# HGRN block: a running state of features by values between blocks of tokens, and a diagonal summed over features

**Trace summary.** The page is one execution under the profiler, slowest core; times in us unless marked ns, Lnnn a source line. Parts: engine busy times, 40 slices in busy tenths (PEclk is TensorE's granted clock), DMA queues, the critical chain, the costliest instruction groups (busy, mean ns, idle before and its releaser), DMA issues.

```text
span 1083.1 us, 13983 instructions
## 1 busy us (share of the span) xinstructions
PE 1061.3 (98%) x5474; PEld 849.9 (78%) x5474; DVE 621.6 (57%) x1179; ACT 446.3 (41%) x823; POOL 27.4 (3%) x41
## 2 busy tenths in 40 slices
PE   8999999999999999999999999999999999999997
PEld 7877788888879888888888888889877775666575
DVE  6466655445355666632566653543867774666757
ACT  5344332232345343421334343443445445556640
POOL 0000000000010000000000000200000001000000
PEclk9999999999999999999999999999999999999999
DMA  7421122322331833232232332333111212411012
GB/s 268 159 76 59 60 78 97 97 97 96 121 117 60 315 97 98 89 126 83 89 100 95 100 134 93 117 129 117 59 59 50 87 41 75 179 40 39 21 59 77
DMA packets 29103, 107.06 MB, mean 99 GB/s; under 512 B 3226, under 2 KB 3370, under 8 KB 28400
## 3 DMA queue, kind: packets, MB, share of 16 engines
q1 hardware_dynamic: 24864, 86.13, 23.9%
q0 software_dynamic: 4032, 19.96, 5.3%
q10 hardware_dynamic: 144, 0.10, 0.0%
HBM read 101.44 MB, written 7.36 MB: 100 GB/s over the span
## 4 chain that ended last, share of the span: by engine, by line
PE 92%; DVE 4%; ACT 2%; issue 1%; DMA 1%; SPq 0%; DVEq 0%; ACTq 0%
PE ps L715 26%; PE ps L717 25%; PE ps L716 25%; PE ps L1102 2%; PE ps L1136 2%; PE ps L997 2%; PE ps L1119 1%; PE ps L861 1%; PE ps L834 1%; PE ps L846 1%; PE ps L1069 1%; PE ps L1034 1%; PE ps L986 1%; PE ps L731 1%; DMA XT<-xt 1%
## 5 line engine op out<-in xcount | busy, mean ns | idle before, releaser
L715 PE MATMUL ps<-XH,whi 128*128 128x512 f32 (+1 forms) x864 | 337.3, 390 | 2.7 <-DVE XL L1553 2.7
L717 PE MATMUL ps<-XH,wlo 128*128 128x512 f32 (+1 forms) x864 | 327.4, 379 | 0.0
L716 PE MATMUL ps<-XL,whi 128*128 128x512 f32 (+1 forms) x864 | 327.2, 379 | 0.0
L1540 DVE TENSOR_TENSOR wlo<-raw,whi 128x1024 fp32r<-128x1024 f32 (+1 forms) x158 | 189.3, 1204 | 156.6 <-ACT whi L1199 156.1
L715 PEld LDWEIGHTS ps<-XH,whi 128*128 128x128 f32 x864 | 162.9, 189 | 42.7 <-issue 9.8
L1199 ACT CAST whi<-raw 128x1024 fp32r<-128x1024 f32 (+1 forms) x158 | 161.2, 1027 | 83.6 <-PE ps L717 55.9
L717 PEld LDWEIGHTS ps<-XH,wlo 128*128 128x128 f32 x864 | 163.0, 189 | 31.3
L716 PEld LDWEIGHTS ps<-XL,whi 128*128 128x128 f32 x864 | 163.2, 189 | 27.4 <-issue 0.2
L715 PE MATMUL ps<-whi,GH 128*128 128x512 f32 x176 | 68.8, 391 | 0.0
L716 PE MATMUL ps<-wlo,GH 128*128 128x512 f32 x176 | 68.5, 389 | 0.0
L717 PE MATMUL ps<-whi,GL 128*128 128x512 f32 x176 | 68.5, 389 | 0.0
(11 more groups left out here) (282 smaller groups left out, 1345.1 us busy)
## 6 DMA issues: line engine op xcount, KB each, us to landing
raw<-wp SPq DMA_DIRECT2D x150, 512.0 KB, 3.5
vec_dram<-row_dram POOLq DMA_DIRECT2D x1, 3072.0 KB, 12.8
H<-x POOLq DMA_DIRECT2D x1, 2048.0 KB, 8.1
x_dram<-H POOLq DMA_DIRECT2D x1, 2048.0 KB, 7.7
A<-w1c POOLq DMA_DIRECT2D x2, 1024.0 KB, 6.4
A<-x_dram POOLq DMA_DIRECT2D x1, 2048.0 KB, 12.9
y<-A SPq DMA_DIRECT2D x8, 256.0 KB, 2.0
raw<-wp SPq DMA_DIRECT2D x4, 402.0 KB, 4.7
```

The source lines that it names most:

```text
L715: self.e.matmul(o, ah, bh, start=start, stop=False)
L716: self.e.matmul(o, ah, bl, start=False, stop=False)
L717: return self.e.matmul(o, al, bh, start=False, stop=stop)
L1540: self.e.tensor_tensor(wlo[BUF[i]][:, 0:w], raw[i % NR][:, 0:w], whi[BUF[i]][:, 0:w].bitcast(F), ALU.subtract).then_inc(sems["lo"], 1)
```

**Timings so far.**

| | before |
|---|---|
| time, median of 3 runs (lowest to highest) | 1085.46 us (1085.35 to 1085.88) |
| the profiled execution's own time | 1085.15 us |
| its span | 1083.1 us |
| mean granted clock of TensorE, share of full speed | 0.998 |
| TensorE busy | 1061.3 us (98%) |
| VectorE busy | 621.6 us (57%) |
| ScalarE busy | 446.3 us (41%) |
| TensorE's share of the chain of work that ended last | 92% |

**Computes.**

```python
def step(state, inp):
    qx, kx, lf, vx = inp
    b = jnp.cumsum(lf, axis=2)
    diff = b[:, :, :, None, :] - b[:, :, None, :, :]
    decay = jnp.where(causal, jnp.exp(jnp.where(causal, diff, 0.0)), 0.0)
    att = jnp.einsum('bhtd,bhsd,bhtsd->bhts', qx, kx, decay)
    o = att @ vx + jnp.einsum('bhtd,bhde->bhte', qx * jnp.exp(b), state)
    b_last = b[:, :, -1:, :]
    state = (jnp.exp(b_last[:, :, 0, :])[..., None] * state
             + jnp.einsum('bhsd,bhse->bhde', kx * jnp.exp(b_last - b), vx))
    return state, o
```

**Patch.** The scores between blocks go. In their place the decayed keys `K1` of the first three blocks are turned by a transpose into `KT`, and three products of `KT` with the values give the contribution of each block to a state of 128 features by 128 values (two heads; the mask `BLK1` clears the squares between heads, and the factor 16 cancels its value of 1/16). VectorE runs the recurrence over the blocks with the decay of a whole block (`DEX`), and `h_pv` adds the product of the state with the decayed queries `Q1` for blocks 1 to 3. The diagonal becomes a product `QK` of q and k on VectorE, summed over the features of each head by a matmul whose moving side is two columns of `BLK1`, and spread over the identity. `h_prep` of the first two levels moves one stage ahead. The rest of the seven levels is as before.

```diff
             en.h_start(p)
             yield
             en.h_q1(p)
-            en.h_diag(p)
-            yield
-            en.h_off(p, 0)
             en.h_prep(p, 0)
             en.h_prep(p, 1)
+            yield
+            en.h_diag(p)
             en.h_mult(p, 0)
             yield
-            en.h_off(p, 1)
+            en.h_state(p, 0)
             yield
+            en.h_state(p, 1)
             for n in range(7):
                 if n + 2 < 7:
                     en.h_prep(p, n + 2)
...
         KL = region(G0 + 5632, 2, S)
         Q1 = region(G0 + 6656, S)
         K1 = region(G0 + 7168, S)
-        K2 = region(G0 + 7680, 3, 128)
-        TA = region(G0 + 8064, 2, 1280)
+        QK = region(G0 + 7680, S)
+        TA = region(G0 + 8192, 2, S)
+        KT = region(G0 + 9216, 3, 128)
+        ST = region(G0 + 9600, 3, 128)
         ones = TA[:, 0, 0:128]
 
         SPb = region(0, 2, 1280)
...
                     f.then_inc(sems["zx"], 1)
 
             def h_diag(self, p):
-                q, k = HG[:, p, 0, :], HG[:, p, 1, :]
-                self.wait_ge("hk", p + 1)
-                self.wait_ge("hq", p + 1)
-                for j in range(2):
-                    r = slice(64 * j, 64 * j + 64)
-                    if p:
-                        self.wait_ge("h_ta", 16 * p)
-                        self.wait_ge("h_ln", p)
-                    for c in range(4):
-                        cs = slice(c * 128, c * 128 + 128)
-                        f = self.e.matmul(ps[2 + j][:, cs], k[r, cs], q[r, cs], start=True, stop=True)
-                    f.then_inc(sems["h_dg"], 1)
-
-            def h_off(self, p, half):
-                self.wait_ge("h_qk", 2 * p + 2)
-                self.wait_ge("h_k2", 3 * p + 3)
-                for j in range(2):
-                    r = slice(64 * j, 64 * j + 64)
-                    if half == 0:
-                        self.wait_ge("h_ta", 16 * p + j + 1)
-                    else:
-                        self.wait_ge("h_oc", 4 * p + j + 1)
-                    for m in range(3):
-                        ci, cj = PAIRS[3 * half + m]
-                        ks = K1[r, ci * 128:ci * 128 + 128] if cj == ci + 1 else K2[r, ci if cj == ci + 2 else 2, :]
-                        f = self.e.matmul(ps[2 + j][:, m * 128:m * 128 + 128], ks, Q1[r, cj * 128:cj * 128 + 128],
-                                          start=True, stop=True)
-                    f.then_inc(sems["h_of"], 1)
+                self.wait_ge("h_qk", 3 * p + 1)
+                self.wait_ge("blk1", 3)
+                if p:
+                    self.wait_ge("h_ta", 16 * p)
+                    self.wait_ge("h_ln", p)
+                for c in range(4):
+                    f = self.e.matmul(ps[3][:, 2 * c:2 * c + 2], QK[:, c * 128:c * 128 + 128], BLK1[:, 0:128:64],
+                                      start=True, stop=True)
+                f.then_inc(sems["h_dk"], 1)
+                self.wait_ge("h_qk", 3 * p + 3)
+                for c in range(3):
+                    cs = slice(c * 128, c * 128 + 128)
+                    f = self.e.transpose(ps[2][:, cs], K1[:, cs], ID)
+                f.then_inc(sems["h_dk"], 1)
+
+            def h_state(self, p, step):
+                if step:
+                    return
+                self.wait_ge("h_kc", p + 1)
+                self.wait_ge("h_ta", 16 * p + 2)
+                self.wait_ge("hv", 4)
+                for c in range(3):
+                    f = self.e.matmul(ps[3][:, 128 + c * 128:256 + c * 128], KT[:, c, :], HI[:, c, 128 * p:128 * p + 128],
+                                      start=True, stop=True)
+                f.then_inc(sems["h_kv"], 1)
 
             def h_prod(self, p, n):
                 u, lev = n % 2, 7 * p + n
                 self.wait_ge("h_m", 3 * lev + 3)
-                self.wait_ge("h_oc", 4 * p + 4)
+                self.wait_ge("h_kc", p + 1)
+                if n:
+                    self.wait_ge("h_st", 3 * p + 1)
                 self.wait_ge("h_ta", 16 * p + 2 + 2 * (n - 1))
                 bj = ps[2 + u][:, :].rearrange("p (j q) -> p j q", j=2)
                 for c in range(4):
...
 
             def h_pv(self, p):
                 self.wait_ge("h_ta", 16 * p + 16)
-                self.wait_ge("h_oc", 4 * p + 4)
+                self.wait_ge("h_st", 3 * p + 3)
                 self.wait_ge("hv", 4)
                 self.wait_ge("avv", 4)
                 self.wait_ge("h_ot", p)
...
                         f = self.e.matmul(ps[4][r, ci * 128:ci * 128 + 128], HI[:, ci, h * 64:h * 64 + 64],
                                           TA[:, j, ci * 128:ci * 128 + 128], start=(ci == 0), stop=(ci == 0),
                                           skip_group_check=True)
-                for ci in range(3):
-                    for j in range(2):
-                        r, h = slice(64 * j, 64 * j + 64), 2 * p + j
-                        w = 384 - 128 * ci
-                        f = self.e.matmul(ps[4][r, S - w:S], HI[:, ci, h * 64:h * 64 + 64],
-                                          TA[:, j, OFF_AT[ci]:OFF_AT[ci] + w], start=False, stop=(ci == 2),
-                                          skip_group_check=True)
+                for c in range(1, 4):
+                    cs = slice(c * 128, c * 128 + 128)
+                    f = self.e.matmul(ps[4][:, cs], ST[:, c - 1, :], Q1[:, cs], start=False, stop=(c == 3),
+                                      skip_group_check=True)
                 f.then_inc(sems["h_av"], 1)
 
             def h_norm(self, p):
...
                 b = HG[:, p, 2, :]
                 self.wait_ge("sc", 12)
                 self.wait_ge("h_m", 21 * p)
-                self.e.activation(T1[:, 1, :], b, ACT.Exp).then_inc(sems["h_x"], 1)
-                self.wait_ge("h_d", 3 * p + 1)
-                self.e.activation(T1[:, 0, :], T1[:, 0, :], ACT.Exp).then_inc(sems["h_x"], 1)
-                self.wait_ge("h_d", 3 * p + 3)
-                self.e.activation(DEX[:, 4:7], DEX[:, 0:3], ACT.Exp).then_inc(sems["h_e"], 1)
-
-            def h_off(self, p, half):
-                for j in range(2):
-                    self.wait_ge("h_of", 4 * p + 2 * half + j + 1)
-                    self.wait_ge("h_av", p)
-                    self.e.copy(TA[:, j, 512 + 384 * half:896 + 384 * half], ps[2 + j][:, 0:384]).then_inc(sems["h_oc"], 1)
+                self.e.activation(T1[:, 1, 128:512], b[:, 128:512], ACT.Exp).then_inc(sems["h_x"], 1)
+                self.wait_ge("h_d", 2 * p + 1)
+                self.e.activation(T1[:, 0, 0:384], T1[:, 0, 0:384], ACT.Exp).then_inc(sems["h_x"], 1)
+                self.wait_ge("h_d", 2 * p + 2)
+                self.e.activation(DEX[:, 4:6], DEX[:, 0:2], ACT.Exp).then_inc(sems["h_e"], 1)
+
+            def h_diag(self, p):
+                self.wait_ge("h_dk", 2 * p + 2)
+                self.wait_ge("h_kv", p)
+                self.e.copy(KT, c4(ps[2][:, :])[:, 0:3, :]).then_inc(sems["h_kc"], 1)
 
             def h_prep(self, p, n):
                 lev = 7 * p + n
...
 
             def h_start(self, p):
                 b = HG[:, p, 2, :]
-                tot = c4(b)[:, :, 127:128]
+                tot = c4(b)[:, 0:3, 127:128]
                 self.wait_ge("sc", 12)
-                self.e.tensor_tensor(c4(T1[:, 0, :]), tot.to_broadcast([P, 4, 128]), c4(b),
+                self.e.tensor_tensor(c4(T1[:, 0, :])[:, 0:3, :], tot.to_broadcast([P, 3, 128]), c4(b)[:, 0:3, :],
                                      ALU.subtract).then_inc(sems["h_d"], 1)
-                self.wait_ge("h_k2", 3 * p)
-                self.e.tensor_tensor(DEX[:, 2:3], b[:, 255:256], b[:, 383:384], ALU.add).then_inc(sems["h_d"], 1)
+                self.wait_ge("h_st", 3 * p)
                 self.e.tensor_copy(DEX[:, 0:2], c4(b)[:, 1:3, 127]).then_inc(sems["h_d"], 1)
 
+            def h_q1(self, p):
+                q, k = HG[:, p, 0, :], HG[:, p, 1, :]
+                self.wait_ge("hq", p + 1)
+                self.wait_ge("hk", p + 1)
+                self.wait_ge("h_dk", 2 * p)
+                self.e.tensor_tensor(QK, q, k, ALU.mult).then_inc(sems["h_qk"], 1)
+                self.wait_ge("h_x", 2 * p + 1)
+                self.wait_ge("h_av", p)
+                self.wait_ge("h_rm", p)
+                self.wait_ge("h_ot", p)
+                self.e.tensor_tensor(Q1[:, 128:512], q[:, 128:512], T1[:, 1, 128:512], ALU.mult).then_inc(sems["h_qk"], 1)
+                self.wait_ge("h_x", 2 * p + 2)
+                self.e.tensor_tensor(K1[:, 0:384], k[:, 0:384], T1[:, 0, 0:384], ALU.mult).then_inc(sems["h_qk"], 1)
+
             def h_diag(self, p):
+                eye = ID.rearrange("p (o t) -> p o t", o=1).to_broadcast([P, 4, 128])
                 for j in range(2):
-                    self.wait_ge("h_dg", 2 * p + j + 1)
+                    self.wait_ge("h_dk", 2 * p + 1)
                     self.wait_ge("h_av", p)
                     self.wait_ge("sc", 12)
```

(46 more changed lines are left out.)

**Forecast.** TensorE was taken to bound the kernel, busy 27.90 of 28.00 us in the stretch shown. From 1085.5 us, 10.5 us saved on TensorE and 1.5 us of added waits gave 1076.5 us, range 1073.5 to 1080.5 us.

**Effect.** Run time stayed within half a per cent, down by 0.27%.

| | before | after |
|---|---|---|
| time, median (lowest to highest), 11 runs each | 1085.46 us (1084.8 to 1086.69) | 1082.85 us (1081.16 to 1084.56) |
| ratio, with its 95% interval | | 0.9973 (0.9964 to 0.9982) |
| the profiled execution's own time | 1085.15 us | 1084.56 us |
| its span | 1083.1 us | 1082.6 us |
| mean granted clock of TensorE | 0.998 | 0.994 |

The change is faster by 2.6 us, where 9 us were forecast. The profiled execution of after is the slowest of its eleven. The executions spread with TensorE's mean granted clock: three at 0.997 took 1081.16 to 1081.50 us, one at 0.996 took 1083.37 us, and seven at 0.993 or 0.994 took 1082.38 to 1084.56 us.

A forecast was written before the change was run, and what follows sets the result against it.

The forecast's parts named there:

- TensorE's saving: On TensorE, each pair of heads loses 6.3 us and gains 2.8 us: 3.5 us less, 10.5 us for three pairs.
- the diagonal sums with the transposes: New TensorE work per pair: eight instructions for diagonal sums, 0.5 us (at most 0.8), and three transposes, 0.2 us.
- the values: TensorE's value products after the change: 0.92 us and six more instructions, 1.5 us a pair.
- VectorE's added work: On VectorE, three short products go; a q-k product and three running-state products come: some 0.5 us more a pair.
- VectorE has 4 us to spare in the stretch: Where the change acts, VectorE is busy 23.90 of 28.00 us, leaving about 4 us before it becomes the limit.
- the waits that would come of it: TensorE waits with VectorE 85% busy and the state product queued before the second level: 0.3 to 0.8 us a pair, 1.5 us in all.
- ScalarE, which the prediction said has room: ScalarE copies less after the change and has room; no size was given.
- The strongest way to a slower end: TensorE's in-order queue: transposes await decayed keys, state two evictions; these and later levels cost 5 us a pair, giving 1090 us.

**Why the prediction was wrong.**

It forecast 1076.5 us (1073.5 to 1080.5); the kernel took 1082.85 us. The direction was right, the size was not: 2.6 us were gained where 9 us were forecast.

**The main cause of the measured outcome.** The change takes 9.7 us of work from TensorE, which bounds the kernel, and most of it does not reach the end. In the profiled execution 3.2 us go in the first two pairs of heads, mostly because VectorE was full already; 3.4 us go at the third pair, where a wait grows by 1.6 us and TensorE then runs at half its clock, which costs 1.65 us; and 3.1 us go at 1010 us, where its clock falls again. That execution is the slowest of eleven; the median keeps 2.6 us. Three experiments show the first two losses. With VectorE's work for the state taken away, 1.95 of the 3.2 us came back. With products that nothing uses in the late waits the third pair's products ran at full clock, and the kernel took 1080.17 us against 1085.86 us of before on that chip. With the saved time of each pair put back as idle products, the kernel was 3.1 us slower than before by the ratio, and in its profile almost all of that was lost at the third pair: this cost of the change stays when TensorE has as much to do as before. What makes the clock fall at 1010 us is not shown.

**TensorE's saving, forecast at 10.5 us: near.** It measured 9.7 us. Two terms were short: the diagonal sums with the transposes, forecast at 0.7 us a pair, take 1.09 us, and the values, forecast at 1.5 us, take 1.71 us. VectorE's added work, forecast at 0.5 us a pair, came out so: its busy time went from 621.6 to 623.2 us.

**VectorE has 4 us to spare in the stretch: the step that failed.** The prediction took 23.9 of 28 us busy as room for 4 us, and priced the waits that would come of it at 1.5 us for all three pairs. In the 14 us from 763 to 777 us of before VectorE was busy for 13.53 us, so there was none where TensorE was to become faster. In the first two pairs alone 3.2 us were lost, of which 0.8 us is a wait for ScalarE, which the prediction said has room. With the three state operations, some 1.3 us a pair, taken from VectorE and one copy on ScalarE in their place (the mask and the recurrence left out), TensorE came through those two pairs 1.95 us sooner, and ScalarE's 0.8 us stayed. So VectorE is the limit there for most of the loss. The mechanism had been named; its size was wrong by reading a mean.

**What the prediction did not look at: the third pair's place among other work.** TensorE's diagonal product, 1.7 us, used to run just ahead of its wait for the stick-breaking mixer, another mixer woven into the same stages; the change puts it one stage later, behind that wait. On VectorE the differences of two levels (`h_prep`), 1.35 us, now stand ahead of the softplus that the wait is for. The wait went from 1.83 to 3.40 us; with the differences alone moved back it was 1.93 us. To see this the order of the other mixers in the same stages was needed; the forecast priced the pairs as though they were alike.

**What it left out: the clock.** The prediction gave it no term. Behind the wait of 3.40 us the granted clock fell to 0.50 of full speed, and the eight instructions behind it took 3.72 us, where the same ones took 2.07 us before the change. With the wait filled by products they took 2.07 us again at a clock of 1.00. The Trainium skill, TensorE: Matmul & The Clock Gate, Part 1, says that "the default state is throttled, and activity releases the throttle"; the trace agrees at this wait, with 0.50 granted just after the engine had stood still and 1.00 where it had been fed. At 1010 us the clock fell to 0.50 for some 7 us after waits of 0.23 and 0.78 us, which cost 3.1 us. With two idle products of 256 columns in place of these waits it stayed at 1.00, but it did so in five profiles that have the waits too, so the products are not shown to be the reason.

**What stays open.** The wait alone does not decide whether the clock falls. It fell after 1.93 us at the stick-breaking block with the differences moved back, and not after 1.83 us there before the change; and at 1010 us the same waits left it at 1.00 in the profile of before and in those of four of the runs. Near 10 us, long before the changed code, the clock of before is at 0.50 for 3 us and that of after at 1.00, and after reaches the changed code 0.47 us ahead. So one profile of each kernel does not give the clock's share of the medians, and how often the second fall comes was not counted. That the executions of after with a mean clock of 0.997 took 1081.16 to 1081.50 us and those with 0.993 or 0.994 up to 1084.56 us fits a fall of some 3 us in many of them, but does not say where it lies.

**The strongest way to a slower end** was transposes and evictions that hold TensorE's queue for 5 us a pair. It did not come: the only such wait is the 0.8 us for ScalarE's copy of the transposed keys in the second pair.

**What to carry to other kernels.**

Before counting time taken from the busiest engine as won, read the second busiest in windows as short as the stages that get faster: a mean of 85% was two stretches, one of them at 97%, and there TensorE's gain became in part a wait. When a lane is woven into others, look for each of its repetitions at what stands on either side of every wait, since work moved from ahead of a wait to behind it can lengthen the wait: here 1.7 us moved so and the wait grew by 1.6 us. A wait on TensorE can cost more than its length, because the clock may fall behind it; filling a wait of 3.4 us, even with useless products, was worth 1.65 us here.

**What the runs showed of the hardware that was not expected.**

An f32 product of 512 columns with a full set of 128 weights took 0.86 us, one of 256 columns 0.45 us (3.56 us for eight); yet the value products with 64 columns of weights, issued in turn to the two halves of PSUM's partitions, start every 0.06 us for 128 columns, about half the 0.10 us of the other 128-column instructions. A price read from products with 64 columns of weights was about half the price of those with 128, and two runs with idle products, sized by it, got twice the dose that was meant.

Diagonal sums with a moving side of two columns are not cheap: eight such instructions took 757.69 - 756.88 = 0.81 us, 0.10 us each, as much as an instruction of 128 columns. Both come with a full set of weights, which may be what is paid for; no run tested it.
